# Three load slots and a five-entry ring of split weights in place of five slots and four entries

### What does this kernel compute?

```python
shift, scale, gate = jnp.split(jax.nn.silu(cond) @ w_mod + b_mod, 3, axis=-1)   # w_mod 2048 x 6144
h = rmsnorm(x, norm_g) * (1 + scale) + shift
q, k, v, z_a, xbc, z_s, dt_f, dt_b, g_a, g_s = split_cols(h @ w_in, IN_SPLITS)  # w_in 2048 x 19584
...                                             # attention (A) and bidirectional SSD scan (B)
branch_a = (o_a * jax.nn.silu(z_a)) @ w_pa      # w_pa 2048 x 2048
branch_s = y_s @ w_ps                           # w_ps 4096 x 2048
merged = jax.nn.sigmoid(g_a) * branch_a + jax.nn.sigmoid(g_s) * branch_s
return x + gate * (merged @ w_out)              # w_out 2048 x 2048
```

### What does the change do?

`raw` shrinks from five slots to three (4 KB per partition each), and the ring grows from four entries to five (8 KB per partition each, for both parts). TensorE's index into the ring, which took the half's number in its chunk modulo four, takes the half's overall number modulo the ring's length.

```diff
-SLOTS = 5
-RING = 4
+SLOTS = 3
+RING = 5
...
-        w_h = sb("w_h", [P, 4, 2, N], F32R)
-        w_l = sb("w_l", [P, 4, 2, N], F32R)
+        w_h = sb("w_h", [P, RING, 2, N], F32R)
+        w_l = sb("w_l", [P, RING, 2, N], F32R)
...
-                wh, wl = w_h[:, i % 4, kk, 0:n], w_l[:, i % 4, kk, 0:n]
+                wh, wl = w_h[:, (8 * c + i) % RING, kk, 0:n], w_l[:, (8 * c + i) % RING, kk, 0:n]
```

### What does the profiler show before the change?

One profiled execution on the slowest core, in us unless ns is written; L12 is line 12 of the kernel. 1 busy time (PEld: TensorE's weight loads), 2 busy tenths in 40 slices (PEclk: granted clock), 3 DMA queues, 4 the chain that ended last, 5 costly groups with the idle time before them and its releaser, 6 DMA issues.

```text
span 3323.1 us, 43855 instructions
## 1 busy us (share of the span) xinstructions
PE 3049.3 (92%) x18043; PEld 2568.0 (77%) x18043; DVE 1702.2 (51%) x2330; ACT 1439.2 (43%) x2078; POOL 232.6 (7%) x327
## 2 busy tenths in 40 slices
PE   5799888899999999999979989989989999999996
PEld 1699777787777788877759978888877778888885
DVE  0366665565534445444446756565654444555454
ACT  1255445545433344443334544544453334455442
POOL 1000111121000000000010011111110000000001
PEclk7699998999999999999997999999999999999998
DMA  9565444444477865557865544444445776545565
GB/s 365 190 190 159 121 121 122 120 139 129 142 257 272 276 187 150 155 191 246 278 230 148 181 120 138 127 127 122 126 127 180 271 256 199 164 146 164 184 211 176
DMA packets 279575, 598.69 MB, mean 180 GB/s; under 512 B 20596, under 2 KB 24948, under 8 KB 278704
## 3 DMA queue, kind: packets, MB, share of 16 engines
q1 hardware_dynamic: 267008, 555.81, 52.5%
q0 software_dynamic: 12368, 40.08, 3.7%
HBM read 580.05 MB, written 17.86 MB: 180 GB/s over the span
## 4 chain that ended last, share of the span: by engine, by line
PE 66%; DMA 12%; DVE 11%; ACT 6%; issue 3%; POOL 2%; SPq 0%; POOLq 0%; DVEq 0%; ACTq 0%; another core or an unknown queue 0%
PE PM L330 11%; PE PM L331 10%; PE PM L332 10%; PE PM L337 7%; PE PM L338 7%; PE PM L339 7%; PE A L489 5%; DMA raw<-in_w_ps 4%; DVE w_l L313 3%; DVE X L1162 3%; PE A L486 3%; DMA raw<-in_w_in 2%; DMA raw<-in_w_mod 2%; ACT w_h L308 2%; DVE X L1122 2%
## 5 line engine op out<-in xcount | busy, mean ns | idle before, releaser
L313 DVE TENSOR_TENSOR w_l<-raw,w_h 128x1024 fp32r<-128x1024 f32 (+1 forms) x880 | 1094.5, 1253 | 1016.0 <-ACT w_h L308 1002.4
L308 ACT ACTIVATE w_h<-raw 128x1024 fp32r<-128x1024 f32 (+1 forms) x880 | 911.5, 1051 | 951.3 <-PE PM L332 328.0
L330 PE MATMUL PM<-w_h,hT_h 128*128 128x512 f32 x1408 | 583.1, 414 | 44.5 <-DVE w_l L313 42.2
L337 PE MATMUL PM<-hT_h,w_h 128*128 128x256 f32 x2048 | 596.9, 291 | 1.3 <-issue 1.3
L338 PE MATMUL PM<-hT_l,w_h 128*128 128x256 f32 x2048 | 585.2, 286 | 0.0
L339 PE MATMUL PM<-hT_h,w_l 128*128 128x256 f32 x2048 | 584.8, 286 | 0.0
L332 PE MATMUL PM<-w_h,hT_l 128*128 128x512 f32 x1408 | 558.7, 397 | 0.0
L331 PE MATMUL PM<-w_l,hT_h 128*128 128x512 f32 x1408 | 557.9, 396 | 0.0
L330 PE MATMUL PM<-w_h,Z 128*128 128x512 f32 x1024 | 411.3, 402 | 22.4 <-DVE w_l L313 21.7
L331 PE MATMUL PM<-w_l,Z 128*128 128x512 f32 x1024 | 403.2, 394 | 0.0
L337 PEld LDWEIGHTS PM<-hT_h,w_h 128*128 128x128 f32 x2048 | 400.0, 195 | 3.0 <-issue 2.0
(11 more groups left out here) (185 smaller groups left out, 2343.1 us busy)
## 6 DMA issues: line engine op xcount, KB each, us to landing
raw<-in_w_in SPq DMA_DIRECT2D x608, 512.0 KB, 3.8
raw<-in_w_mod SPq DMA_DIRECT2D x192, 512.0 KB, 4.9
raw<-in_w_ps SPq DMA_DIRECT2D x128, 512.0 KB, 6.5
raw<-in_w_pa SPq DMA_DIRECT2D x64, 512.0 KB, 4.7
raw<-in_w_out SPq DMA_DIRECT2D x64, 512.0 KB, 6.6
arena<-in_state_ssm_fwd POOLq DMA_DIRECT2D x16, 256.0 KB, 5.8
arena<-in_state_ssm_bwd POOLq DMA_DIRECT2D x16, 256.0 KB, 6.8
out_state_f_out<-arena POOLq DMA_DIRECT2D x16, 256.0 KB, 2.8
```

The costliest lines, as they stand in the source:

```text
L308: act.activation(w_h[:, k % RING, :, 0:n], half_raw(k, n), ACT.Copy).then_inc(hi_ready, 1)
L313: dve.tensor_tensor(w_l[:, k % RING, :, 0:n], half_raw(k, n), w_h[:, k % RING, :, 0:n].bitcast(F32), ALU.subtract).then_inc(lo_ready, 1)
L330: pe.matmul(out, hi[:, kt, tk], wh, start=bank_first, stop=False, skip_group_check=True)
L337: pe.matmul(out, wh[:, cs], hi[:, kt], start=st and t % 2 == 0, stop=False, skip_group_check=True)
```

### What were the times without the change?

| what | value |
|---|---|
| time, median of 3 runs | 3316.61 us (3315.0 to 3317.84) |
| profiled execution: own time / span | 3324.92 / 3323.1 us |
| TensorE matmul busy | 3049.3 us (92%) |
| weight load of TensorE busy | 2568.0 us (77%) |
| VectorE / ScalarE busy | 1702.2 us (51%) / 1439.2 us (43%) |
| moved by DMA | 598.69 MB, mean 180 GB/s |
| mean granted TensorE clock | 0.947 of full |

### What did the forecast say?

The prediction took TensorE, busy 92% of the span, to set the pace over most of it. It summed 3317 + 200 + 18 - 15 = 3520 us and predicted 3510 us, range 3430 to 3590.

### Faster or slower?

Slower: a run takes 8.5% more time than it did.

| | before | after |
|---|---|---|
| time, median | 3317.23 us (3315.0 to 3321.43, 4 runs) | 3603.46 us (3597.44 to 3606.32, 4 runs) |
| span of the profiled execution | 3323.1 us | 3595.6 us |
| TensorE matmul busy | 3049.3 us (92%) | 3129.8 us (87%) |
| mean granted TensorE clock | 0.947 | 0.925 |
| mean moved by DMA | 180 GB/s | 167 GB/s |

The change makes the kernel slower by 8.55% (ratio 1.0855, 95% interval 1.0841 to 1.0869).

What follows compares the result with a forecast made beforehand.

Steps and rivals of the forecast that it cites:

- Three slots suffice between tiles: Between tiles: 6.1 us of supply plus issue, over three slots, is some 2.2 us a half, under TensorE's 2.77 us.
- The second half's request waits for the first tile, and a period from one pair to the next grows from 9.4 to about 12.5 us: Behind a tile pair: second half requested only at 0.5 us, split at 6.9 us; TensorE, ready at 3.8 us, waits 3.1 us.
- 64 pairs x 3.1 us = +200 us: At all 64 tile pairs: TensorE waits 3.1 us behind each, about +200 us in total.
- The opening, 64 tiles one after the other, loses 18 us: Opening tiles: a slot cycle of about 5.2 us gives 1.75 us a tile against some 1.45, +18 us.
- A credit of 15 us for the fifth ring entry: Ring: a fifth entry gives TensorE 2.77 us more cover when ScalarE and VectorE are detained, credited with 15 us.
- The other side, loads that land faster with fewer in flight: At tiles: faster loads, no stall, and the fifth entry removes most low-half waits, ending at 3270 us; chance of faster 0.07.

### Why was the prediction wrong in size?

The main cause of the outcome is the one forecast: with three slots, a `w_mod` tile, which TensorE reads straight from its slot, holds that slot until TensorE has used it, and so holds back the request of the second half (the second load to be split) behind a pair of tiles. The loss is +239.7 us of span at the 64 pairs (3.74 us each) and +33.3 us in the opening; the stages without tiles changed by -0.5 us. The measured 3603 us lies above the range of 3430 to 3590 us. The terms forecast add up to +203 us, and the two profiled executions differ by 272.5 us. Three terms make up the 70 us between: the pairs 40, the opening 15, and a credit of 15 that did not come. (The medians differ by 286 us, as the profiled execution after took 3597.44 us, 6 under its median, and the one before 3324.92 us, 8 over its.)

- *Three slots suffice between tiles* (2.2 us a half against TensorE's 2.77 us): held. 1370.8 us without tiles before, 1370.3 after.
- *The second half's request waits for the first tile, and a period from one pair to the next grows from 9.4 to about 12.5 us*: held for a period at full clock. In one read on the timeline the request came 0.7 us after the pair's start (0.5 forecast), the products 7.0 us after it (6.9 forecast), and the period was 12.73 us. Not foreseen was that the first half behind the pair is late too (1.76 us); that takes from the wait before the second half and does not lengthen the period. That the request's place is what costs was shown by moving it: with the tile loads queued one half later, and nothing else changed, the kernel took 3492.6 us in place of 3603.5; with four slots the same move took it from 3405.4 to 3341.8 us and left 0.12 us per pair. The 9.4 us was right by luck: it took a window of 225 us to hold 24 pairs, and 22 begin in it, but an undisturbed period of the kernel before does last 9.43 us.
- *64 pairs x 3.1 us = +200 us*: this term was mis-sized. It measured 3.74 us x 64 = 239.7 us. The reckoning took every period at TensorE's full pace. The trace shows that behind the waits TensorE did not keep it: in the stage with 24 pairs the granted clock fell from 0.99 to 0.93, products stood 0.43 us apart behind a 4.3 us wait in place of 0.23 us, and TensorE was busy 27 us longer for the same products, of 90 us lost. The Trainium skill's page "TensorE: Matmul & The Clock Gate", section "HAM oscillation — how this bites in real kernels", describes the same: waits for loads between groups of matmuls let the clock be throttled again, so that the next group starts at half rate. The trace agrees, with the 0.43 against 0.23 us. Sorted by the spacing of their products, 23 of the 61 periods between neighbouring pairs have none 0.40 to 0.46 us apart and last 12.99 us on the mean (9.75 us in the 58 such periods before, so 3.24 us more, near the 3.1 forecast); the other 38 have several and last 14.15 us. TensorE stood still no longer in those (2.80 us against 3.06), so it is the slower products that lengthen them. By this estimate they cost 38 x 1.16 = 44 us, about the 40 us that the term was short. No run took this effect away by itself.
- *The opening, 64 tiles one after the other, loses 18 us*: mis-sized as well. It took 33.3 us more, 0.52 us a tile where 0.30 was forecast from a slot cycle of 5.2 us. From the ninth tile on, a slot was held 6.0 us on the mean from its request to the tile's last product, 4.9 us of it to landing. Over three slots that is 2.0 us a tile, and the trace has one every 2.03 us against 1.49 before. (The 1.45 us a tile taken for the kernel before does not follow from the 313 GB/s named beside it, at which 512 KB take 1.67 us.) With four slots the opening lost 13.8 us.
- *A credit of 15 us for the fifth ring entry*: this step failed. Three slots with the ring left at four entries took 3599.9 us against 3603.5 us with five, equal within the intervals. At the pairs TensorE waits for halves whose loads were requested late, and an entry more of the ring does not issue a load earlier. In the stages without tiles the credit did not show either (-2.4 us with four entries, -0.5 with five). What a fifth entry does beside four or five slots was not run.
- *The other side, loads that land faster with fewer in flight*: in part they did, the median for `w_ps` falling from 6.5 to 4.8 us and that for `w_mod` from 4.9 to 4.5, while `w_in` stayed (3.8 and 3.9). It was not enough: in the period read, the late half still spent 4.0 us on landing and 2.4 us from there to its first product.

One limit was overlooked, though it adds no term of its own to the measured sum, as the period of 12.7 us is longer. The rate of three slots was compared with halves alone. Where tiles ride along, five loads pass in each period; if each held its slot for the 6.76 us of one half read with the tile loads moved, three slots would need 11.3 us for five loads, over the 9.4 us of TensorE. This fits the 1.97 us per pair that the better order of loads, at three slots, still cost. With the split cut to half its length in these stages that fell to 1.18 us, so the split is part of it, through the slot that it holds or through the product that waits for it; the rest stays open.

### What carries over to other kernels?

A slot is held from the request of its load to its release: count what releases each, and take the slots back along the queue to see whose request waits for whom. A load that the bottleneck engine itself must release can turn the slots behind it into a round trip on its own path. Queueing it one half later gave back 111 us here at three slots and 64 at four; slots of its own, which were not tried, would be another way. Check the slot rate (hold time x loads in a period / slots) in the stage with the most loads per period, not in the average one.

A buffer further down the pipeline did not replace one at its head here (3603.5 us with a fifth ring entry, 3599.9 without): it only stores what has been requested in time.

### What was not expected of the hardware?

TensorE's waits cost more than their length. A wait of 4.31 us was followed by products at 1.2 GHz for some 6 us (1064.28 to 1070.5) before they came back to 2.4 GHz. Periods with such products were 1.16 us longer than those without (14.15 against 12.99 us), though TensorE stood still no longer in them. With four slots, where it waited less, the granted clock of the same stage stayed at 0.99.
